# Expert gathers of 2 experts by 64 tokens, a tenth slot for them, and two heads' scores taken from PSUM

### What does this kernel compute?

```python
def one(xt):                                   # xt: 128 tokens x 1024, five such tiles
    q = (xt @ w_pq).reshape(PEER_BLOCK, PEER_HEADS, 2, D_KEY_HALF)
    s = jnp.einsum('thpd,hpkd->thpk', q, sub_keys).astype(jnp.float32)
    ts, ti = lax.top_k(s, PEER_TOPK)           # 16 of 128 keys on either side
    ...
    best_s, best_j = lax.top_k(cand_s, PEER_TOPK)
    idx = jnp.take_along_axis(cand_i, best_j, axis=-1)
    g = jax.nn.softmax(best_s, axis=-1)
    u = expert_u[idx]                          # 8 heads x 16 experts for each token
    act = jax.nn.gelu(jnp.einsum('thkd,td->thk', u, xt).astype(jnp.float32))
    w = (g * act).astype(xt.dtype)
    return jnp.einsum('thk,thkd->td', w, expert_v[idx])

y = h + peer(rms_norm(h, g_ffn), w_pq, sub_keys, expert_u, expert_v)
```

### What does the change do?

A gather now holds 2 experts of 64 tokens. The tokens' rows then need two parts instead of four, which leaves room for a tenth slot; each part is read by one transfer that writes both halves of the partitions. TensorE takes a set of four gathers as two pairs, each gather into 64 partitions, and frees a pair's slots at its end; wst is one buffer of four 64-column tiles instead of two buffers of four 32-column tiles. The first two heads' scores of tile 0 are copied from PSUM to the search's buffers, beside the way through DRAM. FIRST_SLOTS, DIRECT and the test in may_gather also change the plan of the interleaving. Parts of the diff that rename the arrays or change their shapes alone are left out.

```diff
@@ -188,7 +188,7 @@
         if self.i >= min(GATHERS, TOPK * self.route) or self.now < self.landed[self.i]:
             return False
         tile, q = divmod(self.i, PER_TILE)
-        return tile == 0 or q >= 4 or self.now >= self.done_at[self.i - 4] + TOKENS_US
+        return tile == 0 or q >= 2 or self.now >= self.done_at[self.i - 2] + TOKENS_US
 
     def go_on(self):
         pieces = 0
...
@@ -233,7 +233,7 @@
 LOAD_US = 11.0
 TOKENS_US = 11.0
 GATHER_US = 0.95
-DIRECT = 0
+DIRECT = 2
 COST_GLU = (3.8, 7.1, 7.1)
 COST_OUT = (4.7, 7.1, 7.1)
 COST_ATTEND = (2.7, 2.8, 4.0)
...
@@ -380,7 +380,7 @@
 
 
 ITEMS = GATHERS + TILES
-FIRST_SLOTS = 9
+FIRST_SLOTS = 10
 
 
 def slot_plan():
...
@@ -425,9 +425,9 @@
     u_r = sb("u", DT * U_T)
     kT_r, v_r = sb("kT", 4096), sb("v", 4096)
     w_r = sb("w", W_RING * 2048)
-    uv_r, xs4 = sb("uv", FIRST_SLOTS * 2048), sb("xs4", 4 * D)
+    uv_r, xs2 = sb("uv", FIRST_SLOTS * 2048), sb("xs2", 2 * D)
     res_r, idx_r = sb("res", IDX_RING * 16), sb("idx", IDX_RING * 16)
-    wst_r = sb("wst", 2 * 128)
+    wst_r = sb("wst", 256)
     work, srch = sb("work", 3072), sb("srch", 1200)
     sq_r, rz_r = sb("sq", 2 * 512), sb("rz", 2 * 512)
     psum = ctx.enter_context(nc.psum_tensor("psum", [P, 8, 512], F32))
...
@@ -588,7 +589,7 @@
                 if q == H_AT:
                     pool.wait_ge(y_stored, 16 * (tile + 1))
                 else:
-                    pool.wait_ge(v_used, (PER_TILE * tile + q - (q > H_AT)) // 4 + 1)
+                    pool.wait_ge(v_used, (PER_TILE * tile + q - (q > H_AT)) // 2 + 1)
             elif SLOT[m] >= FIRST_SLOTS + 4:
                 pool.wait_ge(blk_ps, GROUPS * BLOCKS)
             elif SLOT[m] >= FIRST_SLOTS + 2:
...
@@ -613,7 +614,7 @@
                 pool.wait_ge(idx_ready, k + 1)
             free(m)
             nc.gpsimd.indirect_dma_start(out=uv[SLOT[m]], out_offset=None, in_=exp_uv,
-                                         in_offset=bass.IndirectOffsetOnAxis(ap=idx[k % IDX_RING][:, 4 * j + kq:4 * j + kq + 1], axis=0)
+                                         in_offset=bass.IndirectOffsetOnAxis(ap=idx[k % IDX_RING][:, 8 * j + kq:8 * j + kq + 1], axis=0)
                                          ).then_inc(uv_landed[SLOT[m]], 16)
         pool.wait_ge(k_stored, 32)
         pool.wait_ge(v_stored, 48)
...
@@ -912,11 +913,14 @@
             pe.wait_ge(diag_ready, k + 1)
             if k % 32 == 0 and k > 0:
                 pe.wait_ge(y_done, k // 32)
-            for s in range(2):
-                for j in range(4):
-                    last = nc.tensor.matmul(psum[32 * j:32 * j + 32, s, :], wst[k % 2][:, j, :], uv[SLOT[item_of(4 * k + j)]][:, D + s * 512:D + (s + 1) * 512],
-                                            start=(k % 32 == 0), stop=(k % 32 == 31))
-            last.then_inc(v_used, 1)
+            for pair in range(2):
+                first, end = (k % 32 == 0 and pair == 0), (k % 32 == 31 and pair == 1)
+                for s in range(2):
+                    for j in range(2):
+                        e = 2 * pair + j
+                        last = nc.tensor.matmul(psum[64 * j:64 * j + 64, s, :], wst[:, e, :], uv[SLOT[item_of(4 * k + e)]][:, D + s * 512:D + (s + 1) * 512],
+                                                start=first, stop=end)
+                last.then_inc(v_used, 1)
 
         @front.part
         def conv(g, j, part):
...
@@ -1175,6 +1179,8 @@
                     last = nc.scalar.activation(xn[g][:, 4 * c:4 * c + 4, t * P:(t + 1) * P], psum[:, 5 + c, :].rearrange("p (c t) -> p c t", c=4), ACT.Copy)
                 last.then_inc(x2T_done, 1)
                 stored[0] += 1
+            if g == 0:
+                reload(2)
 
         @front.part
         def query_out(g, h):
...
@@ -1192,6 +1198,9 @@
             act.wait_ge(aux_ps, a + 1)
             if n >= 2:
                 act.wait_ge(sc_stored[n % 2], 16 * (n // 2))
+            if n < DIRECT:
+                nc.scalar.activation(sc[n].rearrange("p m k -> p (m k)"), aux(a)[:, 0:256], ACT.Copy).then_inc(sc_direct, 1)
+                act.wait_ge(sc_direct, n + 1)
             nc.scalar.activation(sc_out[h % 2][:, 0:NT[g] * 256], aux(a)[:, 0:NT[g] * 256], ACT.Copy).then_inc(sc_ready, 1)
             act.wait_ge(sc_ready, n + 1)
             act.sem_inc(aux_read, 1)
...
@@ -1216,12 +1225,12 @@
         def reload(pieces):
 
             while loaded[0] < pieces:
-                tile, j = divmod(loaded[0], 4)
+                tile, j = divmod(loaded[0], 2)
                 act.wait_ge(hx_stored[tile], 32)
                 if tile >= 1:
-                    act.wait_ge(dots, PER_TILE * (tile - 1) + H_AT + j + 1)
-                for a in range(4):
-                    act.dma_start(xs[32 * a:32 * a + 32, j, :], hx[tile * P + 32 * j:tile * P + 32 * j + 32, D:2 * D]).then_inc(xs_in[j], 16)
+                    act.wait_ge(dots, PER_TILE * tile - 2 + j + 1)
+                rows_of = hx[tile * P + 64 * j:tile * P + 64 * j + 64, D:2 * D]
+                act.dma_start(xs[:, j, :], rows_of[None, :, :].to_broadcast([2, 64, D])).then_inc(xs_in[j], 16)
                 loaded[0] += 1
 
         def gather(i):
...
@@ -1233,10 +1242,10 @@
                 if k >= 2:
                     act.wait_ge(diag_ready, k - 1)
                 nc.scalar.activation(a_act[k % 2], a_dot[k % 2], ACT.Gelu_apprx_tanh).then_inc(acted, 1)
-            if q > H_AT and tile + 1 < stored[0]:
-                reload(4 * (tile + 1) + q - H_AT)
+            if q == PER_TILE - 1 and tile + 1 < stored[0]:
+                reload(2 * (tile + 1) + 1)
             if q == 0 and tile < TILES:
-                reload(4 * (tile + 1))
+                reload(2 * (tile + 1))
             if (q == 7 and tile >= 1) or i == GATHERS + 1:
                 act.wait_ge(y_done, tile)
                 act.dma_start(y_s if tile == 1 else y_p[(tile - 2) * P:(tile - 1) * P, :], uv[SLOT[h_item(tile - 1)]][:, 0:D]).then_inc(y_stored, 16)
...
@@ -1550,24 +1562,26 @@
             elif piece == 5:
                 dve.wait_ge(sp_ps, n + 1)
                 nc.vector.tensor_copy(res[n % IDX_RING], spread_ps[:, :, 1, :]).then_inc(sp_done, 1)
-                nc.vector.tensor_copy(idx[n % IDX_RING].rearrange("p (j c) -> p j c", j=4), spread_ps[:, :, 0, :]).then_inc(idx_ready, 1)
+                nc.vector.tensor_copy(idx[n % IDX_RING].rearrange("p (j c) -> p j c", j=2), spread_ps[:, :, 0, :]).then_inc(idx_ready, 1)
 
         def weights(k):
             n = k // 4
             dve.wait_ge(acted, k + 1)
             dve.wait_ge(sp_done, n + 1)
-            did(nc.vector.tensor_tensor(w4, a_act[k % 2], res[n % IDX_RING][:, :, k % 4], ALU.mult))
+            c = 2 * (k % 4)
+            by_gather = lambda a: a.rearrange("p (c j) -> p c j", c=2)
+            did(nc.vector.tensor_tensor(by_gather(w4), by_gather(a_act[k % 2]), res[n % IDX_RING][:, :, c:c + 2].rearrange("p j c -> p c j"), ALU.mult))
             settled()
-            if k >= 2:
-                dve.wait_ge(v_used, k - 1)
-            nc.vector.tensor_tensor(wst[k % 2], cols[:, None, C_I32:C_I32 + 32].to_broadcast([P, 4, 32]), w4[:, :, None].to_broadcast([P, 4, 32]),
+            if k >= 1:
+                dve.wait_ge(v_used, 2 * k)
+            nc.vector.tensor_tensor(wst, cols[:, None, C_I64:C_I64 + 64].to_broadcast([P, 4, 64]), w4[:, :, None].to_broadcast([P, 4, 64]),
                                     ALU.mult).then_inc(diag_ready, 1)
 
         def gather(i):
             tile, q = divmod(i, PER_TILE)
             if (q == 5 and tile >= 1) or i == GATHERS + 1:
                 m = h_item(tile - 1)
-                dve.wait_ge(v_used, 32 * tile)
+                dve.wait_ge(v_used, 64 * tile)
                 dve.wait_ge(uv_landed[SLOT[m]], landed_in_slot(m))
                 both = uv[SLOT[m]][:, 0:D].rearrange("p (s n) -> p s n", s=2)
                 nc.vector.tensor_tensor(both, both, acc, ALU.add).then_inc(y_done, 1)
...
@@ -1576,14 +1590,14 @@
             if i >= GATHERS:
                 return
             k, j = divmod(i, 4)
-            if q < 4:
-                dve.wait_ge(xs_in[j], 64 * (tile + 1))
+            if q < 2:
+                dve.wait_ge(xs_in[q], 16 * (tile + 1))
             if k >= 2 and j == 0:
                 dve.wait_ge(acted, k - 1)
             m = item_of(i)
             dve.wait_ge(uv_landed[SLOT[m]], landed_in_slot(m))
             row = uv[SLOT[m]][:, 0:D]
-            nc.vector.tensor_tensor_reduce(row, row, xs[:, j, :], 1.0, 0.0, ALU.mult, ALU.add, a_dot[k % 2][:, j:j + 1]).then_inc(dots, 1)
+            nc.vector.tensor_tensor_reduce(row, row, xs[:, j % 2, :], 1.0, 0.0, ALU.mult, ALU.add, a_dot[k % 2][:, j:j + 1]).then_inc(dots, 1)
             if j == 0 and k >= 1:
                 weights(k - 1)
 
```

More of the change, by code:

```diff
@@ L70 @@
 C_GMIX, C_BGATE, C_BDW, C_GCLN, C_BCLN, C_GSUB, C_GQ, C_M, C_NM, C_EPS = 0, 8, 24, 32, 40, 48, 49, 51, 52, 53
-C_I32, C_DW = 54, 86
+C_I64, C_DW = 54, 118
 COLS = C_DW + DT * TAPS
```

(32 more changed lines are left out.)

### What did one profiled run look like?

One profiled execution on the slowest core, in us unless ns is written; L12 is line 12 of the kernel. 1 busy time (PEld: TensorE's weight loads), 2 busy tenths in 40 slices (PEclk: granted clock), 3 DMA queues, 4 the chain that ended last, 5 costly groups with the idle time before them and its releaser, 6 DMA issues.

```text
span 2608.6 us, 29977 instructions
## 1 busy us (share of the span) xinstructions
PE 1781.6 (68%) x10772; PEld 1219.8 (47%) x10772; DVE 1458.6 (56%) x4013; ACT 686.6 (26%) x1584; POOL 718.6 (28%) x649
## 2 busy tenths in 40 slices
PE   8999769989799788996777777785323333233333
PEld 8889647766477575774554555553000000000000
DVE  1551154477643225546767645556756777577764
ACT  2551122466432112335653311111100110001000
POOL 0000112222222002222223322334434444344441
PEclk9989879999899899998988888897556666666665
DMA  8537879975689668996657999999999999999996
GB/s 283 200 114 252 309 273 395 362 293 210 267 339 395 273 239 317 406 363 263 236 218 296 405 369 420 421 421 421 421 364 421 421 421 420 373 420 421 421 420 252
DMA packets 134851, 882.75 MB, mean 338 GB/s; under 512 B 16688, under 2 KB 23216, under 8 KB 32304
## 3 DMA queue, kind: packets, MB, share of 16 engines
q0 software_dynamic: 92880, 673.75, 64.4%
q1 hardware_dynamic: 24448, 171.37, 17.4%
q10 hardware_dynamic: 17376, 35.72, 4.0%
HBM read 860.80 MB, written 19.98 MB: 338 GB/s over the span
## 4 chain that ended last, share of the span: by engine, by line
PE 46%; DMA 36%; issue 7%; DVE 5%; POOL 3%; ACT 2%; ACTq 1%; SPq 0%; DVEq 0%; POOLq 0%
PE psum L641 20%; DMA uv<-in_exp_uv,idx 16%; DMA kT<-in_exp_uv,idx 10%; PE psum L937 8%; PE psum L917 8%; DMA v<-in_exp_uv,idx 5%; PE psum L655 3%; DMA w<-in_exp_uv,idx 2%; POOL uv L615 2%; DMA xs<-hx 1%; PE psum L777 1%; PE psum L795 1%; DVE uv L1586 1%; POOL v L615 1%; PE psum L692 1%
## 5 line engine op out<-in xcount | busy, mean ns | idle before, releaser
L615 POOL DMA_INDIRECT uv<-in_exp_uv,idx x474 | 522.2, 1102 | 1609.4 <-PE psum L917 1073.3
L1586 DVE CUSTOM_DVE_ANT_0 uv<-uv,xs 128x1024 f32<-128x1024 f32 x474 | 575.6, 1222 | 452.4 <-DMA uv<-in_exp_uv,idx 402.9
L917 PE MATMUL psum<-uv,wst 128*32 128x512 f32 x1896 | 444.7, 801 | 375.8 <-DVE wst L1563 344.7
L641 PE MATMUL psum<-xn,w 128*128 128x256 f32 (+1 forms) x3072 | 587.7, 351 | 7.9 <-DVE xn L1297 5.1
L641 PEld LDWEIGHTS psum<-xn,w 128*128 128x128 f32 x3072 | 512.8, 195 | 89.7 <-issue 33.7
L917 PEld LDWEIGHTS psum<-uv,wst 128*32 128x32 f32 x1896 | 78.2, 132 | 570.4 <-DVE wst L1563 405.5
L1235 ACT ACTIVATE small<-small 128x4 f32<-128x4 f32 x160 | 32.9, 205 | 981.8 <-DVE small L1586 981.0
L917 PE MATMUL psum<-v,wst 128*32 128x512 f32 x220 | 127.1, 947 | 76.2 <-DVE wst L1563 76.2
L917 PE MATMUL psum<-kT,wst 128*32 128x512 f32 x224 | 118.2, 939 | 70.5 <-DVE wst L1563 53.2
L917 PE MATMUL psum<-w,wst 128*32 128x512 f32 x220 | 103.0, 1040 | 79.7 <-DVE wst L1563 79.7
L960 ACT ACT_TABLE_LOAD x114 | 146.3, 1283 | 3.9 <-issue 1.8
(11 more groups left out here) (178 smaller groups left out, 2414.5 us busy)
## 6 DMA issues: line engine op xcount, KB each, us to landing
w<-in_wts SPq DMA_DIRECT2D x144, 1024.0 KB, 8.8
xs<-hx ACTq DMA_DIRECT2D x80, 128.0 KB, 13.7
w<-in_caches SPq DMA_DIRECT2D x8, 1024.0 KB, 4.9
uv<-in_exp_uv,idx POOLq DMA_INDIRECT x474, 19.0
srch<-scs ACTq DMA_DIRECT2D x40, 128.0 KB
scs<-work ACTq DMA_DIRECT2D x16, 256.0 KB, 7.5
u<-in_keys SPq DMA_DIRECT2D x3, 1024.0 KB, 5.8
hx<-y ACTq DMA_DIRECT2D x5, 512.0 KB, 6.8
```

The source lines that it names most:

```text
L615: nc.gpsimd.indirect_dma_start(out=uv[SLOT[m]], out_offset=None, in_=exp_uv, in_offset=bass.IndirectOffsetOnAxis(ap=idx[k % IDX_RING][:, 4 ...
L641: last = nc.tensor.matmul(bank(n)[:, part * T:(part + 1) * T], wslot[position(n) % W_RING][:, k, part * P:(part + 1) * P], rows_of[:, k, : ...
L917: last = nc.tensor.matmul(psum[32 * j:32 * j + 32, s, :], wst[k % 2][:, j, :], uv[SLOT[item_of(4 * k + j)]][:, D + s * 512:D + (s + 1) * 512],
L1586: nc.vector.tensor_tensor_reduce(row, row, xs[:, j, :], 1.0, 0.0, ALU.mult, ALU.add, a_dot[k % 2][:, j:j + 1]).then_inc(dots, 1)
```

### How fast was the old version?

| | before |
|---|---|
| time, median of 3 runs | 2608.37 us (2603.71 to 2609.9) |
| the profiled execution: time, span | 2611.04 us, 2608.6 us |
| PE busy, DVE busy, ACT busy, POOL busy | 68%, 56%, 26%, 28% |
| moved by DMA | 882.75 MB, 338 GB/s over the span |
| chain of waits, by engine | PE 46%, DMA 36%, issue 7%, DVE 5%, POOL 3% |
| chain, largest lines | PE L641 (weight blocks) 20%, DMA of gathers 33% (16 + 10 + 5 + 2), PE L937 (convolution) 8%, PE L917 (experts' rows) 8% |
| gather, issue to landing | 19.0 us (median) |
| tokens' rows (xs) | 80 transfers of 128 KB, 13.7 us |

### Faster or slower?

New time over old: 1.0623, so slower.

The changed kernel takes 2767.67 us (median of 4 runs, 2765.7 to 2778.88) against 2608.1 us: a ratio of 1.0623, 95% interval 1.0592 to 1.0654, 159.6 us slower.

The account below looks back on a forecast made before the run. TensorE was taken to hold the kernel until about 1400 us, then the DMA queues filled by expert gathers. Terms 104 + 14 - 70 - 5 gave about 43 us more: 2650 us, range 2570 to 2715.

Parts of the forecast that it names:

- The tokens' rows: Reading the tokens' rows: 5 MB less by the diff, though perhaps asked for later, taken as 5 us less.
- The matmuls: TensorE's eight matmuls per set of four gathers: twice 1.92 us, over 54 sets 104 us more.
- nearly all on the path: Claim that the 104 us of added TensorE time between 200 and 1400 us would nearly all lengthen the kernel.
- the strongest case for the other side: Doubled matmuls half hidden in TensorE's idle tenths, the tenth slot paying in full (85 us): 2575 us.
- hide in the tail: In the tail, four gathers need 10 us of DMA against some 7 us of matmuls, so these cost nothing.
- The tenth slot: Second prompt group's attention: 20 to 35 more gathers, 50 to 85 us off the tail, 10 to 17 us of matmuls.
- The tie: Nine slots freed in fours make one long wait per four gathers, 49 waits and 624.6 us; a tenth breaks it.
- these gathers gain nothing from being early: Tile 0's gathers gain nothing by a tenth slot, since the next tile's indices come late anyway (82.6 us of waiting).
- the 56 forecast: Net gain in us forecast for the tenth slot: 70 saved in the tail for 14 of matmuls.
- The early scores buy nothing: Tile 0's early scores from PSUM: no gain, since the next tile's indices come late anyway.

### Why was the prediction wrong?

The main cause of the slowdown is the form of the transfer of the tokens' rows: with it alone changed back to plain transfers the kernel took 2665.6 us instead of 2767.7 us, 102 of the 160 us. With the rows plain, the wider matmuls cost 54 us and the tenth slot, with the plan that it brought, 34 us; the rest of the change gave back 32 us. (2609.8 - 32 + 54 + 34 + 102 = 2768, each step one measured kernel. In the kernel with 32 columns and nine slots, the one that is 32 us faster than before, half of the tokens' sums were left out. The split depends on the order: undone the other way round, the matmuls count 71 us and the slot 18.)

**The tokens' rows: the step that failed most.** The prediction took them at 5 us less, by 5 MB less to read, and allowed for a later request. Bytes were the wrong measure. A part now comes by one transfer of 512 KB whose source is a block of 64 rows repeated twice, `[2, 64, 1024]`. In the trace such a transfer has 2 packets of 4 bytes where a plain one has 16, and at the last tile boundary, once most of the gathers' rows were in, 2.1 to 2.2 of the sixteen DMA engines were busy. These carried the tokens' rows, 0.16 us each, nearly in turn with the last rows of the gathers, 0.32 us each. An estimate from that is 128 x (0.16 + 0.32) / 2 = 31 us for a part. VectorE waited 31.5 us there for the first part (35.5 us from the issue) and 20.2 us for the second, and in the whole kernel 156.6 us against 45.9 before. By the Trainium skill, DMA: Bandwidth & Descriptors, Rules for kernel authors, an outermost dimension of c keeps a transfer on at most c engines, and the 2.1 to 2.2 engines of this trace agree. The diff showed the repeated dimension in front; the prediction looked at the size only. The waits count nearly in full: 117 us less waiting and 102 us less time with plain rows. In the tail that is because the ring of gathers runs empty during them, and the queues fall from 368 GB/s to 52; there the stretch after the last group's rows is 773 us with plain transfers instead of 823. Ahead of the tail, that VectorE's stream also holds the layer's work is the likely reason, and no run tests it.

**The matmuls: right in kind, too dear.** The prediction had a set of four gathers at twice its time, since two tiles of 64 columns run side by side where four of 32 did. The trace shows 3.65 us for 1.92 at the full clock. (The Trainium skill, TensorEngine Tiling (Array Packing), When to Use Tiling, gives two tiles for 64 columns and four for 32; the trace agrees.) It put 104 us for that on the path; going from 32 to 64 columns cost 54 us with nine slots and 71 us with ten. What failed is "nearly all on the path": with nine slots TensorE was busy 108 us more before the tail, and its idle time there was 53 us less, so about half was hidden. The prediction had named half of them hidden as a part of the strongest case for the other side. That the wider matmuls would hide in the tail was right: 928 and 929 us for it with nine slots, 777 and 773 with ten.

**The tenth slot: the second step that failed.** The prediction had it at 70 us saved in the tail for 14 us of matmuls, by 20 to 35 more gathers in the last group's attention, since a tenth slot would break the tie that makes GpSimd wait once for each four gathers. The tie did not break: from 400 to 1400 us GpSimd still waited 518.4 us for TensorE, against 624.6 before, and in the second group's attention the sets stayed 17 us apart. There were 65 more gathers before the last group's rows, the tail was shorter by 156 us, and the stretch before it longer by 104 us. What was missed is that the plan was recomputed for ten slots everywhere. In the second group it puts the gathers of tile 0 earlier than the ring can deliver them. TensorE, which does its work in the order of the plan, then waits for their weights: in the time before the second group's rows 66.6 us in 19 waits, where with nine slots it was 3.0 us in one. After these waits the sets ran at the lower clock, 6.3 us instead of 3.65, in all 41 us more. Afterwards the queues stand nearly idle (31 GB/s in one slice), and GpSimd waits 263.4 us for the next tile's indices (82.6 before). With the same kernel at ten and nine slots this stretch took 994 and 914 us. The prediction said itself that these gathers gain nothing from being early, and took that for no cost.

With the plan reckoning with nine slots until the last group and with ten from there, and nothing else changed, the kernel took 2577.7 us instead of 2665.6 us, and a tenth slot under the plan of nine changed nothing (2631.4 and 2631.8 us). So the plan for ten is worth 54 us in the last group and costs 88 us in the second. That the 54 are close to the 56 forecast is luck: they are 137 us off the tail for 82 us more in the stretch before it, with 61 gathers more, and not 70 for 14.

**The early scores buy nothing:** not tested alone. They are among the parts that together gave 32 us, for which the prediction had no term beyond 5 us.

The direction was right, by a sum that was 43 us for 160. Without the form of the transfer that sum would have been near, 2665.6 us measured and 2650 forecast, but by two errors that cancel: the matmuls too dear, and the slot taken for a gain of 56 us where it cost 34.

### What carries over to other kernels?

Read the outermost dimension of a transfer as well as its bytes: a repeat put in front of the rows left this kernel's transfer on about two engines, where it also had to take turns with the gathers, and two plain transfers of the same bytes saved 102 us. When a constant also feeds a build-time schedule, a change of it is two changes, the resource and the order; test them apart, and let work move earlier only in the stage where that shortens the end. Halving the tiles that run side by side on TensorE cost nothing here in the stage where the DMA queues set the pace, and about half of the busy time that it added in the stages before.

### What did the hardware show that was not expected?

- One DMA of 512 KB with a repeated source `[2, 64, 1024]` took 35.5 us from issue to use under load. It has 2 packets of 4 bytes where plain transfers have 16, and 2.1 to 2.2 of the sixteen engines were busy while it and the last rows of the gathers were left. Two plain transfers of 64 rows landed in 8.3 us (median).
- The last gather before that boundary, asked for at 2406.05 us, landed 37.3 us later, at 2443 us. That is some 10 us after most of the engines had gone idle (a DMA share of 0.24 from 2433 to 2434 us).
- The same sixteen records of a set took 3.65 us in a busy stretch and 6.3 us in the second group's attention, where TensorE had sat idle 2 to 4 us for the weights just before and the granted clock over 716 to 722 us was 0.51. The sets of 32 columns met the same under the plan for ten slots (1.92 us before, 3.2 to 3.5 us). With the plan for nine slots there were no such waits in that stage, and the sets of 64 columns took 3.65 us. A plan that makes TensorE wait a few microseconds ahead of each set thus pays twice, for the wait and for the slower set behind it.
